# Keys handed over by head dimension, values in seven full tiles and weights one unit at a time, in one decoder step with attention and FFN on one core

## What was changed

The host now also hands over `keys` (head, sequence, 128 dimensions, 896 positions), `values` (head, sequence, 128, 7 tiles of 128 dimensions, position within the tile on the partition), and all weights already cut into units of 128 x 2048. The old positions are in one list: 512 near ones in order, then 384 far ones; the bias table follows this list. In the kernel:

- `turn_keys`, its copies on ACT and DVE and their semaphores are gone; `sample_scores` reads keys as loaded, and writes to T0 and T1 instead of SA and SB.
- A key or value load is one transfer of 3584 bytes a partition. All weight loads read a contiguous megabyte. The gate's 16 columns are an array of their own.
- The sample probabilities take seven full tiles and one of the new rows: eight transposes and eight products where there were nine.
- The positions in the head are drawn anew: `sample_scores(0)` at step 12, probability transposes at 20, prompt product at 26, `sample_scores(1)` at 30, sample transposes at 48, sample products at 56, mixed rows at 64. The orders on ACT, DVE and SP follow.
- The buffers of keys and values get new places (eight for keys, no `k_rows`).

```diff
-            def turn_keys(b):
-                rows = KR[KSLOT[b]]
-                pe.wait_ge(k_in[KSLOT[b]], key_loads(hc, b))
-                if b:
-                    pe.wait_ge(knear_done, n(8, b))
-                    pe.wait_ge(kfar_done, n(8, b))
-                for j in range(4):
-                    turn(T0[:, j * P:(j + 1) * P], rows[:, j, :], P)
-                for j in range(4):
-                    ins = turn(T1[:, j * FAR:(j + 1) * FAR], rows[0:FAR, 4 + j, :], FAR)
-                ins.then_inc(k_turned, 1)
-
             def sample_scores(w):
-                pe.wait_ge(knear_done, n(8, 4 * w + 4))
-                pe.wait_ge(kfar_done, n(8, 4 * w + 4))
-                for bank_, at_, width in ((SA, 0, NEAR), (SB, NEAR, NOLD - NEAR)):
+                for b in range(4 * w, 4 * w + 4):
+                    pe.wait_ge(k_in[b], at(16 * (hc + 1), it, 32))
+                for bank_, at_, width in ((T0, 0, NEAR), (T1, NEAR, NOLD - NEAR)):
...
-            part(u, 6, 10, it, 6)
-            turn_keys(0)
-            part(u, 10, 15, it, 6)
-            turn_keys(1)
-            part(u, 15, 20, it, 6)
+            part(u, 6, 12, it, 6)
+            pe.wait_ge(qp_done, n(2, 2))
+            sample_scores(0)
+            part(u, 12, 20, it, 6)
...
-            turn_keys(2)
-            part(u, 20, 25, it, 6)
+            part(u, 20, 26, it, 6)
...
-            turn_keys(3)
-            part(u, 25, 30, it, 6)
-            pe.wait_ge(qp_done, n(2, 2))
-            sample_scores(0)
-            turn_keys(4)
...
-            sample_scores(1)
-            part(u, 50, 62, it, 6)
+            part(u, 26, 30, it, 6)
             sample_scores(1)
+            part(u, 30, 48, it, 6)
...
+            for j in range(KTILE):
+                turn([SA, SB][j // 4][:, j % 4 * P:(j % 4 + 1) * P], SS[:, j * P:(j + 1) * P], P)
+            turn(SB[0:SAMP, 3 * P:4 * P], SS[:, NOLD:NKEY], P).then_inc(sprobs_turned, 1)
+            part(u, 48, 56, it, 6)
```

SP's new order within a head:

```diff
         def swa_loads(h, cols):
             u = 3 * h + 6
+            load_unit(unit(w_in, cols[0]), u)
+            sp.wait_ge(qk_done, 2 * h + 1)
+            for b in range(3, 6):
+                values(h, b)
+            sp.wait_ge(probs_turned, h + 1)
+            values(h, 2)
+            sp.wait_ge(pv_done, h + 1)
+            for b in range(2):
+                values(h, b)
+            sp.wait_ge(qk_done, 2 * h + 2)
+            values(h, 7)
+            load_unit(unit(w_in, cols[1]), u + 1)
             if h + 1 < HEADS:
+                for b in range(5, NB):
+                    keys(h + 1, b)
+                sp.wait_ge(sprobs_turned, h + 1)
+                keys(h + 1, 3)
+                sp.wait_ge(pvs_done, 2 * h + 1)
+                keys(h + 1, 0)
+                sp.wait_ge(pvs_done, 2 * h + 2)
+                keys(h + 1, 1)
+                keys(h + 1, 2)
+                values(h + 1, 6)
+                keys(h + 1, 4)
+            load_unit(unit(w_in, cols[2]), u + 2)
```

More of the change, by code:

```diff
@@ L62 @@
 NKEY = NEAR + 4 * FAR + SAMP
+NOLD = NKEY - SAMP
+KTILE = NOLD // P
 NEG = -1.0e30
@@ L142, in build @@
     o_kt = o
[L143 to L148, removed]
+    KS, VR = [None] * NB, [None] * NB
+    for b in range(3):
+        VR[3 + b], _ = place(f"v_cache_rows{3 + b}", [P, KTILE, HD], F32, o)
+        KS[b], o = place(f"keys{b}", [P, NOLD], F32, o)
     o_ss = o
     SS, o = place("probs_sample", [P, NKEY], F32, o)
-    PTS, o = place("probs_sample_t", [P, 9, SAMP], F32, o)
+    KS[3], _ = place("keys3", [P, NOLD], F32, o_ss)
+    PTS, o = place("probs_sample_t", [P, KTILE + 1, SAMP], F32, o)
     QP, o = place("q_padded", [P, NB, SAMP], F32, o)
@@ L160, in build @@
     RM, o = place("row_of_sample", [SAMP, NB], F32, o)
-    KR, VR = [None] * 4, [None] * NB
-    KR[2], r = place("k_rows2", [P, 8, HD], F32, o_scr + 4 * T * 4)
-    assert r <= o_att
[L166 to L173, removed]
+    VR[0], r = place("v_cache_rows0", [P, KTILE, HD], F32, o_pt)
+    VR[1], r = place("v_cache_rows1", [P, KTILE, HD], F32, r)
+    assert r - o_pt <= 4 * SEQ * 4
+    VR[2], r = place("v_cache_rows2", [P, KTILE, HD], F32, o_sp)
+    assert r <= o_pt
+    VR[6], r = place("v_cache_rows6", [P, KTILE, HD], F32, o_scr + 4 * T * 4)
+    assert r <= o_att
+    VR[7], _ = place("v_cache_rows7", [P, KTILE, HD], F32, o_hb)
     r = o_hb
[L175 to L178, removed]
+    for b in range(4, NB):
+        KS[b], r = place(f"keys{b}", [P, NOLD], F32, r)
     WG, r = place("w_gate", [RANK, DK], F32, r)
@@ L287, in build, with unit @@
     act_own, dve_own, pool_own = sem("act_own"), sem("dve_own"), sem("pool_own")
[L290 to L297, removed]
+    def unit(w, i):
+        return w[i] if isinstance(i, int) else w[bass.ds(i, 1)].rearrange("o p n -> (o p) n")
     def hb(tile, lo=0, n=T):
@@ L368, in _ @@
         w_in = A["w_in"]
-        for c, col in enumerate((C_QB, C_KB, C_VB, C_QB + P, C_KB + P, C_VB + P)):
-            load_unit(w_cols(w_in, col), raw3, c)
+        for c, col in enumerate((W_QB, W_KB, W_VB, W_QB + 1, W_KB + 1, W_VB + 1)):
+            load_unit(unit(w_in, col), c)
             if c == 1:
@@ L375, in _, with keys @@
         sp.wait_ge(sums_done, 2)
[L377 to L387, removed]
+        def keys(h, b):
+            sp.dma_start(KS[b][:, :], A["keys"][h, b]).then_inc(k_in[b], 16)
@@ L412, in _ @@
+            load_unit(unit(w_in, cols[2]), u + 2)
         for b in range(4):
-            k_rows(0, b)
-        for b in range(2):
-            v_rows(0, b)
+            keys(0, b)
+        values(0, 6)
+        for b in range(4, NB):
+            keys(0, b)
         for h in range(HEADS - 2):
-            swa_loads(h, [h * P + (c + 2 * P) for c in (C_QB, C_KB, C_VB)])
-        swa_loads(HEADS - 2, [C_QA, C_KA, C_VA])
-        swa_loads(HEADS - 1, [C_VA + P, C_GA, C_GA + P])
+            swa_loads(h, [h + c + 2 for c in (W_QB, W_KB, W_VB)])
@@ L475, in down_units @@
             for m in range(DOWN):
-                src = w_down[g] if isinstance(g, int) else w_down[bass.ds(g, 1)].rearrange("o p k m -> (o p) k m")
-                load_unit(src[:, :, m * 512:(m + 1) * 512], raw4, c + m, it, k)
+                load_unit(unit(w_down, g * DOWN + m), c + m, it, k)
                 if after:
@@ L702, in swa_head @@
             ins.then_inc(ot_turned, 1)
-            part(u, 76, 96, it, 6)
+            part(u, 64, 96, it, 6)
         for h in range(HEADS):
@@ L1715, in tiles, with units @@
         return v.reshape(*v.shape[:-1], -1, P)
+    def units(w):
+        return w.reshape(KT, P, -1, P).transpose(2, 1, 0, 3).reshape(-1, P, UNIT)
+    w_in = np.asarray(inputs["w_in"])[0]
     x = np.concatenate([np.asarray(inputs["x_prompt"])[0], np.asarray(inputs["x_sample"]).reshape(SAMP, D)])
     conv = np.asarray(inputs["state_ffn_conv"])[0].reshape(NB * 2, 2 * FT, P)
+    k_old, v_old = (np.asarray(inputs[n])[0][:, _old_positions()].transpose(2, 0, 1, 3) for n in ("cache_swa_k", "cache_swa_v"))
     arrays = {
+        "keys": k_old.transpose(0, 1, 3, 2),
+        "values": v_old.reshape(HEADS, NB, KTILE, P, HD).transpose(0, 1, 3, 2, 4).reshape(HEADS, NB, P, KTILE * HD),
         "x_t": x.reshape(T, KT, P).transpose(2, 1, 0),
```

166 lines of the change are left out of this document (51 added, 115 removed).

## The program it belongs to

```python
xn   = rms_norm(x, g_attn)
proj = xn @ w_in                      # 512 prompt tokens + 8 x 4 sample tokens, 2048 -> 6160 columns
qa, ka, va, ga, za, qb, kb, vb = split(proj)
o_a  = gated_linear_attention(qa, ka, va, za, ga, state)       # 4 heads
# softmax heads (8, head dimension 128): three windows (128,1), (512,4), (2048,16), combined by their denominators
o_b  = dilated_attention(qb, [cache_k; kb], [cache_v; vb])     # the prompt has no cache
h    = x + concat(o_a, o_b) @ w_out
y    = rms_norm(h + conv_ffn(rms_norm(h)) , g_final)           # w_up 2048 -> 11264, w_down 5632 -> 2048
# also returned: new states, the key and value caches moved on by 4 rows, the conv rows
```

## Where the time went without the edit

| | us |
|---|---|
| median of 3 runs | 2659.36 (2658.87 to 2659.84) |
| the profiled execution | 2660.37 |
| its span, first to last instruction | 2658.8 |
| PE busy / DVE / ACT / POOL | 98% / 49% / 28% / 5% |
| mean granted clock of PE, share of full speed | 0.994 |

### Profiler output for the unedited kernel

The page is one execution under the profiler, slowest core; times in us unless marked ns, Lnnn a source line. Parts: engine busy times, 40 slices in busy tenths (PEclk is TensorE's granted clock), DMA queues, the critical chain, the costliest instruction groups (busy, mean ns, idle before and its releaser), DMA issues.

```text
span 2658.8 us, 48384 instructions
## 1 busy us (share of the span) xinstructions
PE 2618.0 (98%) x19708; PEld 2464.9 (93%) x19708; DVE 1299.3 (49%) x2213; ACT 734.5 (28%) x824; POOL 124.3 (5%) x310
## 2 busy tenths in 40 slices
PE   7999999999999999999999999999999999999997
PEld 7998989999999999999999999999999999999996
DVE  5443433344346223555555555655555555555565
ACT  4322222233325213322121212222221212121224
POOL 0000000000000111000000000000000000000002
PEclk9999999999999999999999999999999999999998
DMA  6987887747552994344444353445344444435332
GB/s 185 219 215 202 202 210 189 191 140 242 188 191 76 307 291 118 106 132 163 144 151 143 133 188 125 152 126 187 125 152 135 158 144 151 151 125 188 125 124 83
DMA packets 479924, 436.89 MB, mean 164 GB/s; under 512 B 18864, under 2 KB 445296, under 8 KB 475632
## 3 DMA queue, kind: packets, MB, share of 16 engines
q1 hardware_dynamic: 473296, 412.81, 50.6%
q0 software_dynamic: 6432, 21.21, 2.3%
HBM read 419.52 MB, written 148.40 MB: 214 GB/s over the span
## 4 chain that ended last, share of the span: by engine, by line
PE 96%; DVE 2%; ACT 1%; POOL 1%; DMA 0%; issue 0%; SPq 0%; DVEq 0%; ACTq 0%; POOLq 0%
PE bPA L513 8%; PE bPA L515 7%; PE bPA L514 7%; PE bPB L513 5%; PE bPB L514 5%; PE bPB L515 5%; PE bSB L521 5%; PE bZ L521 4%; PE bT L521 4%; PE bPB L521 4%; PE bSA L513 3%; PE bSA L515 3%; PE bO L513 3%; PE bT L513 3%; PE bT L515 3%; PE bO L515 3%
## 5 line engine op out<-in xcount | busy, mean ns | idle before, releaser
L1154 DVE TENSOR_TENSOR w_low<-w_raw,w_high 128x2048 fp32r<-128x2048 f32 x196 | 448.8, 2290 | 197.6 <-ACT w_high L897 187.0
L897 ACT ACTIVATE w_high<-w_raw 128x2048 fp32r<-128x2048 f32 x195 | 372.0, 1908 | 505.8 <-PE bPB L522 349.0
L513 PE MATMUL bPA<-x_split,w_high 128*128 128x272 f32 (+1 forms) x1376 | 411.3, 299 | 5.1 <-DVE residual L1421 2.4
L515 PE MATMUL bPA<-x_split,w_low 128*128 128x272 f32 (+1 forms) x1376 | 401.1, 291 | 0.0
L514 PE MATMUL bPA<-x_split,w_high 128*128 128x272 f32 (+1 forms) x1376 | 399.3, 290 | 0.0
L513 PE MATMUL bPB<-x_split,w_high 128*128 128x272 f32 x1024 | 299.2, 292 | 0.0
L514 PE MATMUL bPB<-x_split,w_high 128*128 128x272 f32 x1024 | 295.3, 288 | 0.0
L515 PE MATMUL bPB<-x_split,w_low 128*128 128x272 f32 x1024 | 294.9, 288 | 0.0
L513 PEld LDWEIGHTS bPA<-x_split,w_high 128*128 128x128 f32 x1376 | 260.0, 189 | 11.7 <-issue 6.7
L514 PEld LDWEIGHTS bPA<-x_split,w_high 128*128 128x128 f32 x1376 | 260.3, 189 | 1.9 <-issue 1.9
L515 PEld LDWEIGHTS bPA<-x_split,w_low 128*128 128x128 f32 x1376 | 259.9, 189 | 0.0
(11 more groups left out here) (360 smaller groups left out, 5892.4 us busy)
## 6 DMA issues: line engine op xcount, KB each, us to landing
w_raw<-in_w_up SPq DMA_DIRECT2D x88, 1024.0 KB, 5.8
out_v_sample<-in_cache_swa_v SPq DMA_DIRECT2D x112, 584.0 KB, 6.6
out_k_sample<-in_cache_swa_k SPq DMA_DIRECT2D x112, 584.0 KB, 6.5
w_raw<-in_w_in SPq DMA_DIRECT2D x48, 1024.0 KB, 6.1
w_raw<-in_w_down SPq DMA_DIRECT2D x44, 1024.0 KB, 5.0
k_rows<-in_cache_swa_k SPq DMA_DIRECT2D x64, 256.0 KB, 4.9
v_cache_rows<-in_cache_swa_v SPq DMA_DIRECT2D x64, 256.0 KB, 3.7
w_raw<-in_w_out SPq DMA_DIRECT2D x16, 1024.0 KB, 9.1
```

What stands on the lines that cost most here:

```text
L513: pe.matmul(out, w_h, x_h, start=first, stop=False)
L515: return pe.matmul(out, w_l, x_h, start=False, stop=last)
L897: act.activation(WH[c % 2][:, :], RAW[c % 2][:, :], ACT.Copy).then_inc(hi_done, 1)
L1154: dve.tensor_tensor(WL[c % 2][:, :], RAW[c % 2][:, :], WH[c % 2][:, :].bitcast(F32), ALU.subtract).then_inc(lo_done, 1)
```

## Expected

PE's own queue was taken to bound the heads: 6.2 + 0.5 + 0.1 = 6.8 us a head, 54.3 us in eight, plus 0.8 at the start, 55.1 off, giving a median of 2604.3 us, range 2601 to 2612.

## Measured

New time over old: 0.9786, so faster.

The changed kernel takes 2603.97 us (median of 4 runs, 2602.43 to 2604.50), the kernel before on the same chip 2659.6 (4 runs, 2658.87 to 2661.7): a ratio of 0.9786, 95% interval 0.9774 to 0.9799, or 2.1% faster. The profiled execution took 2603.74 with a span of 2602.2. Forecast were 2604.3 and a span of 2603.7, in a range of 2601 to 2612.

A forecast was written before the change was run, and what follows sets the result against it.

The forecast's parts named there:

- PE's queue is the time of the heads: Softmax heads: time is the sum of PE's instructions; transfers and copies count only if PE waits; period 51.5 us.
- Five blocks alone, 4.0 us: Key transpose blocks standing alone at steps 10, 15, 35, 40, 45: removing each saves 0.80 us, 4.0 us a head.
- Three blocks attached, 2.2 us: Key transpose blocks following other small work: removing them saves 0.72, 0.72 and 0.77 us, 2.2 us a head.
- Ninth tile, 0.5, and one transpose, 0.1: Sample products and probability transposes: 16 fewer products save 0.49 us, one transpose less 0.1 us, per head.
- The margins: Moved small operations in the heads: every wait stays covered, the narrowest at the prompt product with 0.4 us to spare.
- rival B: New PE waits at the prompt product or step 56, 0.2 to 1.0 us a head: 2606 to 2612 us; chance 15%.
- Weights unit by unit, 0: Weight loads outside the heads: contiguous units remove short runs but nothing from PE, gain taken as 0.
- The start, 0.8: Kernel start: packed gate columns bring the input's second part 0 to 1.2 us sooner, taken as 0.8 us gained.
- The rule set against the sum: Key transposes: a skill rule of about 81 ns each makes 512 cost 41.5 us, putting the result 8 us higher.
- A: Removed transpose blocks give back only their columns, 0.41 us each: 2627 us; chance 4%.
- C: Faster loads do help, which needs PE to wait for DMA somewhere now: below 2600 us; chance 3%.
- D: Sample products at step 56 wait 7.6 us a head for the last value load, clock 1.6 more: 2678 us; chance 2%.

The follow-up runs named there:

- blocks put back: Changed kernel with eight unread blocks of eight transposes per head put back on PE, each alone among the last 32 steps: 2654.28 us.
- grouped blocks: Changed kernel with the same 64 transposes per head put back as one group behind step 84: 2653.3 us.
- merged groups: Changed kernel with both sample-score groups laid directly behind the prompt scores and the prompt product, two changeovers fewer per head: 2604.30 us.
- the two runs with short runs: Changed kernel with weights read in 512-byte runs (w_down 2 KB): 2604.05 us; then keys and values in 512-byte runs too: 2604.47 us.
- the run that forced it: Changed kernel with each head's last value load issued behind the weight load, three key loads and the sample transposes (last head: weight load only): 2661.01 us.

## Afterwards

### Why the prediction was right, step by step

**PE's queue is the time of the heads.** Right. The period was forecast at 51.5 and is 51.39, full of PE work at clock 1.00, and blocks put back cost what blocks removed gave: 0.80 each by the rows, 0.78 by the period.

**Five blocks alone, 4.0 us.** Right, within 0.1: 0.80 by the rows of before and by those of eight blocks put back, whose period says 0.78.

**Three blocks attached, 2.2 us.** Mis-sized, by 0.14 a head or 1.1 us in all. The step that failed is "other small work, which keeps its own change back". There is next to no change back to keep: 0.02 to 0.03 us by the grouped blocks, nothing by the merged groups, where 0.08 was taken. The distance 138.80 to 139.52 stops at the start of the next matmul, when the last of the block's length has not yet shown. Measured to the second ordinary start, as the single blocks had been, the three read 0.76, 0.79 and 0.79, 0.02 under a block alone.

**Ninth tile, 0.5, and one transpose, 0.1.** Right: 0.45 and 0.12. A product of 128 rows costs what one of 96 did.

**The margins.** The narrowest was forecast at 0.4 us and measured 0.38; moving the product by two steps made it a wait. This was as near as the working suggested, no other cover failed, and rival B's price of 0.2 to 1.0 us a head was the right size: 0.51.

**Weights unit by unit, 0.** Right, shown by the two runs with short runs: their medians differ from the changed kernel's by 0.1 and 0.5 us, inside the scatter of its own two medians, 2603.97 and 2602.59.

**The start, 0.8.** Too small by 0.5; its part of the sum is 1.3 us by the first mark. The cause named, the gate's short runs, is the right one. The value was a choice between 0 and 1.2 us, made from ACT's idle time of 0.92 us in front of the second part of the input. But that idle time is no bound on how much sooner the part can come: the first part came sooner as well, ACT with it, and its idle time grew to 1.51. Arrivals against arrivals would have been the rows to use. The clock, which the prediction feared at this place, took the same in both profiles: from the first wide matmul to the first mark it is 43.21 us before and 43.20 after. In four other executions of the same work it took about 1 us more, of which the last section shows one, so a comparison of two profiles could as well have shown 0.2 as 1.3.

**The sum.** 0.14 x 8 = 1.1 us from the attached blocks and 0.5 from the start are more gain than forecast. The ninth tile and its transpose gave 0.57 a head where the unrounded terms were 0.58. The span was thus forecast at 2603.7 and is 2602.2, 1.5 too high. That the median came within 0.3 us is luck beside this: the forecast took off 1.0 us, by which the profiled execution before lay above its median, and the one after lies 0.2 below its own.

**The rule set against the sum,** about 81 ns for a matmul of 128 columns with its weight load by the Trainium skill, TensorE: Matmul & The Clock Gate, Back-to-back issue gap, doesn't hold for these transposes: 0.78 us for eight is 97 ns each, four of them only 96 wide, and ten transposes of 128 take 1.09 us.

**The rivals.** A fell by the blocks put back, C by the short runs. B and D didn't happen in the changed kernel, but both mechanisms are real. D's estimate of 7.6 us of wait and 1.6 of clock a head stands beside 7.4 and about 2.0 in the second head of the run that forced it, and beside 6.0 and about 1.8 in the mean of its seven long waits. What kept D away is the landing: the second head's last value load, issued ahead of the weight unit at 138.7, lands in 3.4 us, well inside the 10.7.

### What to carry to other kernels

When one engine is busy all of a period, a removed instruction gives back its distance in the timeline. Read this distance from the last ordinary start before it to the second ordinary start after it, less two ordinary distances, in the same way for every piece, because the end of a small operation shows only behind it. Work that the host can do once (a transpose of the keys) is worth its PE time; a layout with longer runs is worth nothing for loads that are already covered, except in front of the first input, where PE has nothing to do yet. And count the margin of every wait when work is taken out from in front of it: the cover goes with the work, and a wait that comes back costs its printed length, a little more for work that can no longer overlap, and, from a length of 1.8 us on in these runs, sometimes the clock.

### What the runs showed of the hardware that was not expected

- **A wait of PE costs more than its print.** It is about 0.24 us in front of the prompt product, where the weight load waits too, and 0.05 to 0.09 in front of the sample products.
- **The same wait can cost the clock or not.** In the heads, waits of 0.55 to 1.57 us left it at 1.00, one of 1.83 brought it to 0.58 in the 4 us behind it, and seven of 4.9 to 7.4 all brought it to 0.50. Between two executions of the changed kernel even the same wait differs. At the entry of the output projection PE waits 2.44 us in both, up to 809.09 in the first profile:

```profile
808.00:812.00 4.00, 2.91 (x14) 2.94 (x15) 1.30 (x4) 0.00 (x0) 0.90 (x1) 0.67 0.54 166
812.00:816.00 4.00, 4.00 (x31) 4.00 (x31) 0.00 (x0) 0.77 (x2) 0.00 (x0) 0.90 0.49 170
```

  and up to 809.12 in the second:

```profile
808.00:812.00 4.00, 2.88 (x23) 2.91 (x24) 1.32 (x4) 0.00 (x0) 0.90 (x1) 1.00 0.54 172
```

  The first wide matmul of the FFN starts 186.15 us later in the first (995.24) and 184.62 later in the second (993.74). These 1.5 us are nearly all of the difference of the spans, 2602.2 and 2600.6. The two executions with single and grouped blocks differ at this place in the same way, 186.14 against 184.61.
- **The same start runs at different clocks.** These are 30 to 35 us, first of the changed kernel, then of the one with merged groups, whose work up to there is the same and whose first wide matmul starts at 27.64 against 27.31:

```profile
30.00:35.00 5.00, 5.00 (x38) 5.00 (x37) 4.48 (x7) 1.34 (x1) 0.00 (x0) 0.89 0.28 118
```

```profile
30.00:35.00 5.00, 5.00 (x29) 5.00 (x28) 4.48 (x7) 1.68 (x1) 0.00 (x0) 0.64 0.35 143
```

  In the second 29 matmuls are made in the five microseconds, in the first 38, and the first mark is at 71.96 instead of 70.51; 0.33 of this 1.45 is the later start, 1.1 the clock. The start and the entry of the projection together can move a time by about 2.6 us; that they account for the two groups of times is likely, and argued only, since a profile shows one execution of each.
- **Run length costs the DMA engines time, and PE nothing where the loads are covered.** 512-byte runs (2 KB for `w_down`) instead of 3.5 and 8 KB moved the same bytes with 50.7% of the engines' time instead of 43.6%, and a weight unit in the second head landed in 6.8 us instead of 5.1. Runs of 64 bytes held up the input queued behind them: 128 KB delayed its first two parts by 2.8 and 1.8 us.
